# An eight-core encoder kernel: weight sums that start six pairs later with a split store, and a new order of the first loads

## The diff under test

In the first stretch the load of K's weights starts at the first token tile instead of the second; the loads of the second token group wait until K's weights have landed; the loads of the third group (and two small constants ahead of them) wait until Q's weights have landed. VectorE empties the bank of the twelfth transposed tile ahead of the fourth group's `rstd` and of `apply(12)` instead of behind them. In attention, the weight sums of unit u begin at pair 8 + 49u/10 instead of 2 + 51u/10; S1 and S2 fall on one pair, S3 and S4 on the next, where they had been spread over three. S1 and S2 are stored by a transfer of their own, issued as soon as S2 is there, and S4 by another; S1 of the next unit waits for the first, S4 for the second.

```diff
--- before.py
+++ after.py
@@ -106,11 +106,11 @@
 GT_OFF = [64, 66, 68, 70, 80, 82] + [112 + 2 * j for j in range(10)] + [72, 74, 76, 78, 179, 181]
 W2A_PIECES = ((149, 0, 16), (183, 16, 22))
 W2B_PIECES = ((165, 0, 14), (147, 14, 16), (196, 16, 20), (132, 20, 21), (214, 21, 22))
-WV23_AT, WOA_AT = 9, 24
+WV23_AT, WOA_AT = 8, 23
 RAW_SUMS_AT = {}
 for _u in range(4 * NP):
-    for _k, _dc in ((1, 0), (2, 1), (3, 1), (4, 2)):
-        RAW_SUMS_AT.setdefault(2 + 51 * _u // 10 + _dc, []).append((_u, _k))
+    for _k, _dc in ((1, 0), (2, 0), (3, 1), (4, 1)):
+        RAW_SUMS_AT.setdefault(8 + 49 * _u // 10 + _dc, []).append((_u, _k))
 NT_AFTER = {(0, 0): 1, (0, 1): 2, (1, 0): 5}
 
 
@@ -296,7 +296,7 @@
         wraw_in = [count("wraw_in%d" % i) for i in range(2)]
         wsum_made = count("wsum_made")
         wraw_out = [count("wraw_out%d" % i) for i in range(2)]
-        wsum_out = count("wsum_out")
+        wsum_out = [count("wsum_out12"), count("wsum_out4")]
         w2_cast = [count("w2_cast%d" % l) for l in range(2)]
         w2a_in = count("w2a_in")
         w2b_in = count("w2b_in")
@@ -1282,9 +1282,9 @@
             take_tr(9)
             apply(11)
             take_tr(10)
+            take_tr(11)
             rstd(3)
             apply(12)
-            take_tr(11)
             apply(13)
             for g in range(2, 7):
                 n0 = 4 * (g + 1)
@@ -1447,7 +1447,7 @@
                 if k == 1:
                     dve.wait_ge(*wraw_in[u % 2].at(u))
                     if u >= 1:
-                        dve.wait_ge(*wsum_out.at(u - 1))
+                        dve.wait_ge(*wsum_out[0].at(u - 1))
                     V.tensor_tensor(out=S1, in0=A21, in1=A22, op=ALU.add).then_inc(*wsum_made.up("S1", u))
                 elif k == 2:
                     dve.wait_ge(*wsum_made.at("S1", u))
@@ -1456,6 +1456,8 @@
                     V.tensor_tensor(out=A21, in0=A11, in1=A21, op=ALU.subtract).then_inc(*wsum_made.up("S3", u))
                 else:
                     dve.wait_ge(*wsum_made.at("S2", u))
+                    if u >= 1:
+                        dve.wait_ge(*wsum_out[1].at(u - 1))
                     V.tensor_tensor(out=S4, in0=A12, in1=S2, op=ALU.subtract).then_inc(*wsum_made.up("S4", u))
 
             epi = iter(())
@@ -1669,7 +1671,7 @@
             nc.gpsimd.memset(identf, 0.0).then_inc(*ident_f32.up("zero"))
             pool.wait_ge(*ident_f32.at("zero"))
             nc.gpsimd.affine_select(out=identf, in_=identf, compare_op=ALU.not_equal, fill=1.0, base=0, pattern=[[-1, 128]], channel_multiplier=1).then_inc(*ident_f32.up("diagonal"))
-            pool.wait_ge(*xin[0][1].at(0))
+            pool.wait_ge(*xin[0][0].at(0))
             nc.gpsimd.dma_start(out=wk_s, in_=rows(w_in_d[:, 1024:1280])).then_inc(*wqkv_in["k"].up16())
             pool.wait_ge(*xin[1][1].at(1))
             nc.gpsimd.dma_start(out=wv_s, in_=rows(w_in_d[:, 1536:1792])).then_inc(*wqkv_in["v"].up16())
@@ -1699,10 +1701,12 @@
                 place = wcs_d[l][p, w].rearrange("q s (k c) -> q (s k) c", k=4)
                 pool.wait_ge(*wraw_in[b].at(u))
                 nc.gpsimd.dma_start(out=place[:, 0:8, :], in_=wraw[b][:, :, 0:128]).then_inc(*wraw_out[b].up16(u))
+                pool.wait_ge(*wsum_made.at("S2", u))
+                nc.gpsimd.dma_start(out=place[:, 16:24, :], in_=wsums[:, 0:2].rearrange("q s k c -> q (s k) c")).then_inc(*wsum_out[0].up16(u))
                 pool.wait_ge(*wsum_made.at("S3", u))
                 nc.gpsimd.dma_start(out=place[:, 8:16, :], in_=wraw[b][:, :, 128:256]).then_inc(*wraw_out[b].up16(u))
                 pool.wait_ge(*wsum_made.at("S4", u))
-                nc.gpsimd.dma_start(out=place[:, 16:28, :], in_=wsums.rearrange("q s k c -> q (s k) c")).then_inc(*wsum_out.up16(u))
+                nc.gpsimd.dma_start(out=place[:, 24:28, :], in_=wsums[:, 2]).then_inc(*wsum_out[1].up16(u))
 
             def w2_to_bf16(l, j):
                 nc.gpsimd.dma_start(out=w2s_d[l][:, :, j, :].rearrange("h p c -> p h c"), in_=w2_d[l][j * 128:(j + 1) * 128, :].rearrange("p (h c) -> p h c", h=2)).then_inc(*w2_cast[l].up16())
@@ -1769,7 +1773,9 @@
 
             load_x(0)
             dma(out=gvec, in_=gvecs_d[0:1, :].partition_broadcast(128)).then_inc(*gain_in.up16("x"))
+            sp.wait_ge(*wqkv_in["k"].at())
             load_x(1)
+            sp.wait_ge(*wqkv_in["q"].at())
             dma(out=cheb, in_=cheb_d).then_inc(*fconst_in[0].up16())
             dma(out=jrev, in_=jrev_d).then_inc(*fconst_in[1].up16())
             load_x(2)
@@ -1863,7 +1869,8 @@
             sp.wait_ge(*side.at("op0", 15, 2))
             for u in (4 * NP - 2, 4 * NP - 1):
                 sp.wait_ge(*wraw_out[u % 2].at(u))
-                sp.wait_ge(*wsum_out.at(u))
+                for c_ in wsum_out:
+                    sp.wait_ge(*c_.at(u))
             load_w7(0, 0)
             load_w7(0, 1)
             for blk in range(2):
```

## What the kernel has to compute

```python
def even_mixer(h, w_in, w_out, ...):
    z = h @ w_in                       # Fourier part | q | k | v
    f = fourier_mix(zf)                # real part of a 2-D DFT
    a = diff_attention(q, k, v, ...)   # 4 heads, two softmax maps each, T5 bias
    return jnp.concatenate([f, a], axis=-1) @ w_out

def swiglu(h, w1, w3, w2):
    return (jax.nn.silu(h @ w1) * (h @ w3)) @ w2

h = x
for i in range(2):
    h = h + (even_mixer or odd_mixer)(rms_norm(h, g_mix[i]))
    h = h + swiglu(rms_norm(h, g_ffn[i]), w1[i], w3[i], w2[i])
return rms_norm(h, g_final)
```

## The kernel as it stood

| what | value |
|---|---|
| median time, of runs | 1899.55 us (lowest 1898.46) |
| profiled execution: own time / span of the slowest core | 1898.72 / 1897.7 us |
| spans of the eight cores | 1882.4 to 1897.7 us |
| busy: TensorE, VectorE, ScalarE, GpSimd | 93%, 56%, 55%, 10% |
| attention's value products (line 660), first and last start | 177.0 and 831.5 us |
| TensorE busy, granted clock, 20 to 40 us | 7.92 of 20 us, 0.84 |
| the same, 170 to 200 us | 15.79 of 30 us, 0.85 |
| the same, 200 to 300 us | 94.02 of 100 us, 0.99 |

### Profiler output for the unedited kernel

The page is one execution under the profiler, slowest core; times in us unless marked ns, Lnnn a source line. Parts: engine busy times, 40 slices in busy tenths (PEclk is TensorE's granted clock), DMA queues, the critical chain, the costliest instruction groups (busy, mean ns, idle before and its releaser), DMA issues.

```text
span 1897.7 us, 36166 instructions; the slowest of 8 cores (1882.4 to 1897.7 us)
## 1 busy us (share of the span) xinstructions
PE 1772.4 (93%) x12527; PEld 970.3 (51%) x12527; DVE 1066.0 (56%) x2300; ACT 1046.2 (55%) x1479; POOL 198.8 (10%) x260
## 2 busy tenths in 40 slices
PE   5798799999988999899999999999999999999995
PEld 3575455566655665554444444444544444444442
DVE  3773456656656668776553555422628554255575
ACT  3564678888877888864440345135765453044411
POOL 0001223223222222000001000110000000000000
PEclk8999899999999999999999999999999999999998
DMA  9425798776889986134366343815004445024342
GB/s 222 139 68 91 155 207 149 150 145 121 178 191 204 223 160 150 48 101 154 119 192 125 100 156 117 150 39 84 12 20 136 150 148 187 1 92 150 119 151 89
DMA packets 124321, 246.41 MB, mean 130 GB/s; under 512 B 13168, under 2 KB 87152, under 8 KB 123376
## 3 DMA queue, kind: packets, MB, share of 16 engines
q0 software_dynamic: 83104, 86.52, 26.9%
q1 hardware_dynamic: 40896, 157.31, 25.8%
q10 hardware_dynamic: 144, 0.26, 0.0%
HBM read 241.44 MB, written 60.29 MB: 159 GB/s over the span
## 4 chain that ended last, share of the span: by engine, by line
PE 75%; DVE 7%; issue 7%; DMA 6%; ACT 5%; DVEq 0%; POOL 0%; SPq 0%; ACTq 0%; POOLq 0%
PE psum L785 27%; PE psum L831 12%; PE psum L660 9%; PE psum L643 5%; PE psum L869 3%; PE psum L842 3%; PE psum L850 3%; DMA wcs<-arena 2%; PE psum L713 2%; PE psum L705 2%; ACT arena L1042 1%; PE psum L514 1%; DMA arena<-w_in 1%; PE psum L709 1%; ACT arena L1033 1%
## 5 line engine op out<-in xcount | busy, mean ns | idle before, releaser
L785 PE MATMUL psum<-arena 128*128 128x512 bf16 x2464 | 534.8, 379 | 3.1 <-DVE arena L1379 1.4
L785 PEld LDWEIGHTS psum<-arena 128*128 128x128 bf16 x2464 | 240.0, 98 | 295.2 <-issue 9.4
L660 PE MATMUL psum<-arena 128*128 128x129 bf16 x4096 | 317.1, 222 | 17.0 <-DVE arena L1348 15.0
L660 PEld LDWEIGHTS psum<-arena 128*128 128x128 bf16 x4096 | 253.2, 98 | 116.5 <-issue 86.2
L831 PE MATMUL psum<-arena 128*128 128x512 bf16 x1408 | 308.0, 379 | 0.0
L1535 DVE TENSOR_TENSOR arena<-psum,arena 128x512 f32<-128x512 f32 x264 | 180.5, 687 | 209.3 <-ACT arena L1068 163.9
L1038 ACT ACTIVATE arena<-psum 128x1024 bf16<-128x1024 f32 x244 | 243.5, 1023 | 86.8 <-PE psum L644 80.7
L1068 ACT COPY arena<-psum 128x512 f32<-128x512 f32 x264 | 152.3, 581 | 168.4 <-PE psum L785 168.1
L831 PEld LDWEIGHTS psum<-arena 128*128 128x128 bf16 x1408 | 136.9, 98 | 161.2
L643 PE MATMUL psum<-arena 64*128 64x512 bf16 x512 | 177.4, 382 | 27.6 <-ACT arena L1033 11.1
L1042 ACT ACTIVATE arena<-psum,arena 128x1024 bf16<-128x1024 f32 x168 | 181.2, 1113 | 34.1 <-PE psum L644 30.3
(11 more groups left out here) (168 smaller groups left out, 1867.6 us busy)
## 6 DMA issues: line engine op xcount, KB each, us to landing
arena<-wcs SPq DMA_DIRECT2D x88, 896.0 KB, 8.0
arena<-x SPq DMA_DIRECT2D x48, 512.0 KB, 6.2
arena<-w POOLq DMA_DIRECT2D x44, 512.0 KB, 9.0
wcs<-arena POOLq DMA_DIRECT2D x88, 256.0 KB, 7.5
wcs<-arena POOLq DMA_DIRECT2D x44, 384.0 KB, 5.1
w2s<-w POOLq DMA_DIRECT2D x44, 256.0 KB, 7.5
arena<-dft SPq DMA_DIRECT2D x8, 1024.0 KB, 10.4
out<-arena SPq DMA_DIRECT2D x15, 512.0 KB, 2.6
```

The source lines that it names most:

```text
L660: i = mm(psum[:, c0:c0 + 129], lhsT=Pb[G % 4][:, idx * 128:(idx + 1) * 128], rhs=Vp[h // 2][:, kt, h % 2, 0:129], start=(pos == 0 and idx ...
L785: i = mm(bank(b), lhsT=left[:, kk, :], rhs=right[:, kk, :], start=(first and kk == 0), stop=(kk == 3), skip_group_check=True)
```

## A guess before measuring

TensorE (93% busy) was taken to bound the kernel, so the waits removed count: 6 + 11 + 9 = 26 us, 1899.5 - 26 = 1873.5 us, range 1860 to 1889.

## On the chip

Run time stayed within half a per cent, down by 0.48%.

The changed kernel took 1894.97 us in the median; its ratio to the kernel before is 0.9952, 95% interval 0.993 to 0.9975. By that ratio the change is worth 0.0048 x 1900 = 9.1 us, where 26 were forecast, and 1889 was the upper end of the range. The ratio leaves out the executions in which the cores of one die ran at a lower granted clock, and the medians do not, so the median of 1894.97 us cannot be set against the table of the kernel before. The profiled execution took 1897.73 us; its slowest core is core 7 again.

What follows compares the result with a forecast made beforehand.

Steps and rivals of the forecast that it cites:

- First stretch: Before attention: K's weight wait ends nearly entirely; of 17.3 us of TensorE waits (K, V, a copy), 6 us counted as kept.
- Start of attention: Attention's third pair: VectorE's 15.3 us wait for its raw block goes, and with it about 11 us of TensorE idle.
- The split store: Attention: store issued about two pairs (5 us) earlier, so most S1 waits and 9 us of TensorE's bias-product waits go.
- What was feared: First stretch: the third token group starts only after Q's weights, so its norms may come last; some 10 us if starved.
- The term put at nothing: Attention: the forecast has no term for the output projection's weights being loaded behind unit 23 instead of 24.
- The waits for ScalarE: Attention: TensorE's 11.1 us of waits for ScalarE were to stay.
- The rival outcome that was named: Norms starved some 10 us, late raw blocks cost 35 us, against 26: about 1918 us; slower by over 2%: 0.03.

## Afterwards

### Why the prediction was wrong

The change was forecast to save 26 us in three parts (6 in the first stretch, 11 at the start of attention, 9 from the split store) and saved about 9 us (ratio 0.9952, 0.993 to 0.9975). Two parts came about as forecast. The main causes of the 17 us that are missing are two: the third part, 9 us, did not come at all; and of the 12 us that attention had gained by its tenth DFT copy it lost 8 again before its end, with one wait grown by 4.4 us through a constant of the diff which the forecast had passed over.

- **First stretch, forecast 6 us: right in the mean, the size partly by luck.** Attention starts at 169.7 us in the mean of the cores instead of 176.3, 6.6 us earlier. The wait for K's weights went entirely, as reasoned; the 6 itself was a guess out of 17.3 us of waits, and the wait for V's weights hardly moved (6.9 to 6.3 us on core 7). What was feared came too, in small: TensorE waits longer for normalized tiles (13.3 us instead of 9.4 on core 7). With this stretch alone changed the ratio was 0.9952 (0.9925 to 0.998), so the gain is not eaten later.
- **Start of attention, forecast 11 us: right.** VectorE stood 11 to 15 us in the first weight sum, waiting for its raw block, and TensorE 10.7 us behind it in the mean. With the sums six pairs later that wait is gone (0.7 us left, of a later copy, which was there before too), and the time from the first to the tenth DFT copy fell from 78.5 to 66.3 us, by 12.2. Of these, 10.6 us lie between the first copy and the second, which is the wait. Another 1.2 lie between the second and the third, where the matmuls after the idle time run slower: on core 7 before, the granted clock is 0.50 from 198 to 200 us and 0.66 from 200 to 202, and four matmuls of line 699 take 1.86 us there, 1.02 at full clock.
- **The split store, forecast 9 us: wrong, nothing came.** The step that failed: since the store is issued about two pairs earlier, most of VectorE's waits for it were to go, and 9 of TensorE's 15.0 us of waits for bias products with them. VectorE's waits did shrink, but TensorE's did not follow. With the load of the output projection's weights put back behind unit 24, the kernel with one store instead of two was as fast, 0.9923 against 0.9924, although VectorE waited 18.6 us for stores instead of 13.2; TensorE's wait for bias products was 12.3 us with one store and 13.9 with two. The 5.4 us between them were time in which TensorE lost nothing that its waits show. And of TensorE's 11.1 us for bias products before (mean of the cores; the forecast took the 15.0 of core 7, the worst) nearly half, 5.0, is one wait between 480 and 560 us, just behind the load of the output projection's weights, which the split hardly touches: it is 5.2 us in the later kernel with one store, 4.0 with two, and at most 0.6 with that load moved away.
- **The term put at nothing: the load of the output projection's weights, one unit earlier.** GpSimd issues all of these transfers in program order, and that load waits for the logits of step 255, in pair 127. With the new pairing and the new constant GpSimd reached it at pair 121 and not at 126, stood for 7.5 us (core 7), and then issued the load, a raw block and unit 24's stores in 4 us, into the Fourier weights' loads. The stores took about 20 us to land, where the median is 6.6; VectorE stood 11.4 us in S1, and TensorE 8.5 to 10.8 us on every core, 9.4 in the mean instead of 5.0. With the load put back behind unit 24 alone, the wait was 4.0 us and the ratio 0.9924 (0.9894 to 0.9954). The earlier place alone, put into the kernel before, made it 13.2 us and lengthened attention by 10.7. So the constant took about 5 us back. Moved on behind unit 30, with all else as in the change, the load makes no such wait at all: attention is 8.1 us shorter (648.7 to 640.6) and the ratio 0.9910 (0.9885 to 0.9936) against 0.9949 (0.9933 to 0.9964), about 17 us instead of 10. Some 4 to 5 of these 8 us the kernel before had lost too, by its wait of 5.0 us at this place.
- **The waits for ScalarE, forecast to stay,** grew from 21.5 to 25.1 us in the mean of the cores (all lines), and to 29.3 with the load behind unit 30. Why is open. The waits do not account for all of attention's time either: those named are 0.7 us longer in sum after the change, and attention is 4.0 shorter.
- **The rival outcome that was named**, late token groups and raw blocks that make the kernel slower, did not come: after the change VectorE waits for no raw block at all in attention.

On transfers that different engines issue the Trainium skill (DMA: Bandwidth & Descriptors, "Issuing engines are not separate DMA queues") says that they run on the same 16 DMA engines and interleave. The trace agrees: the stores of GpSimd's queue that landed in about 20 us ran beside SyncE's loads of the Fourier weights, with the DMA engines' busy share, as the profile counts it, at 1.01 from 488 to 498 us.

Still open: why GpSimd's standing still and the heap of loads cost what they do. Undoing the standing still (load behind unit 24) took TensorE's wait from 9.0 or 9.4 to 4.0 us, and taking the load away from there (behind unit 30) took the rest, with the Fourier weights still loaded at that place; no run moved the Fourier weights and left the load.

### What to carry to other kernels

A queue that issues transfers in program order is a schedule too: when its other work is moved in time, look up every wait in it against the event it waits for, down to a single constant, as one unit too early made a wait of 4.0 us into one of 9 here. An engine's waits are worth only what the bounding engine waits for just behind them: place them side by side in time before they are counted, on more cores than one. And a wait with the bounding engine idle in the same microseconds, as at the start of attention here, could be counted in full, with 1.2 us on top for the clock.

### What the hardware showed that was not expected

- After 11.3 us of idle time TensorE's granted clock was 0.50 for 2 us (the lower of its two levels, 1.2 of 2.4 GHz) and 0.66 in the mean of 2 more (core 7 before, from 198 us). In the mean of the cores the stretch that holds this, between the second and the third DFT copy, took 13.9 us before and 12.7 after. After the stall near 510 us the granted clock was 0.50 over 508 to 518 us, and TensorE worked 4.4 us of that.
- A store of 256 KB took about 20 us from issue to landing when six transfers were issued within 5 us beside another queue's loads, and 6.6 us in the median.
- With the new order of the first loads one core of each neighbouring two (0 and 1, 2 and 3, and so on) starts attention 3.8 to 8.4 us ahead of the other, in all six profiled executions that have it; with the old order the two are 0.1 to 4.2 us apart. Which of the two is ahead changes: core 3 started at 163.5 us in one execution of the changed kernel and at 173.3 in the next. The slowest core, whose time counts, was a later one in five of the six; the later ones start attention at 173 to 175 us in the mean where they started at 177 before, so there the first stretch brought 3 to 4 us and not 6.6.
